# From the token mixer to the FFN in a streaming encoder trunk: another way to the mean square of the residual sum

## The chip, the cores and the metric

One Trainium2 chip, all eight cores, in two dies of four. Every core runs the same program on its own 128 prompt tokens, 4 halo tokens ahead of them and 16 sample tokens (T = 148 columns), with all weights streamed from HBM. The cores don't talk to each other. The metric is the device time of the slowest core in microseconds.

## What is computed

The reference is one layer of a trunk for two request groups. Cut to what the change touches:

```python
cs = jax.nn.silu(c); ada = cs @ w_ada + b_ada
sh1, sc1, gt1, sh2, sc2, gt2 = jnp.split(ada[:, None, :], 6, axis=-1)
h = rmsnorm(x, g_pre_mix) * (1.0 + sc1) + sh1
m = token_mixer(h, ...)                     # ends in (ga * y_a + gb * y_b) @ w_o
x = x + gt1 * rmsnorm(m, g_post_mix)        # the residual sum, x1 below
h = rmsnorm(x, g_pre_ffn) * (1.0 + sc2) + sh2
gate, val = jnp.split(h @ w_up, 2, axis=-1) # gate goes through a causal conv of width 3
ff = (silu(causal_dwconv(gate)) * val) @ w_down
x = x + gt2 * rmsnorm(ff, g_post_ffn)
```

rmsnorm(x) divides by the root of the mean of x*x over the 1024 channels, plus eps, and multiplies with a gain per channel.

## The kernel before

Channels lie on the partitions: X, M and Z are [128, 8, 148], with channel 128k + p at [p, k]. All matrix products are float32, and each float32 matmul stands in the trace as two MATMUL records. Products are numbered n = 4 to 67. Products 22 to 25 project branch B and 26 to 29 branch A, 30 to 33 (N_O) are the output projection and 34 to 55 (N_UP) the up projection, gate and value in turn. The rest is the down projection. Product n has 256 output channels and writes PSUM bank n % 4.

Each engine has its program written out by hand. TensorE runs product(n), and after it the steps listed for n (steps[n]). ScalarE and VectorE have the same loop over n with steps of their own. Semaphores order the engines.

Weights come in units of 1 MB (128 x 2048) through a ring of seven slots, raw_weights. SP issues the loads in the order of LOADS, and load number n is held until the unit of load n - 7 has been used. Units 16 to 23 of w_ada carry the last third of the adaLN product: shift2 and gain2. ADA_LATE says behind which product each is used.

Between the layers the following happens. ScalarE squares products 30 to 33 (L645) and writes them times gain1 into M (L614). TensorE sums the squares with a matrix of ones (mixer_squares, L1348). ScalarE makes the reciprocal root rstd (model_rstd, L585 and L586). VectorE makes x1 = X + M * rstd for three pairs of channel blocks and GpSimd for the fourth (x1_piece, L285 and L286). ScalarE squares x1 (L596), TensorE sums (x1_squares, L1366), and the second rstd follows. Meanwhile VectorE and GpSimd multiply x1 by scale2 (times_scale2, L291), and VectorE copies the adaLN rows (L740) and, after their transposes (ada_columns), adds the biases (L745). It then multiplies by the second rstd (L966), adds shift2 (L968) and masks the halo (L970) for each half of the channels. Product 34 waits for the first half ("h2", 1) and in its middle for the second.

Some lines that belong to other stages and are named below: L277 and L381 are GpSimd's subtractions in the prefix stage. L720 is a small VectorE step there. L887 takes the last attention level, and the semaphore "taken" counts these. L904 and L905 make K and Q times their decays, and TensorE's L1310 transposes the first. L909 grows the states. L1047 multiplies a value product with its gate, and L652 copies a gate product.

## Time and profile before

| | |
|---|---|
| time, median of 3 | 462.62 us (462.45 to 463.2) |
| profiled execution, span of its slowest core (7) | 471.1 us |
| spans of cores 0, 1, 2, 3 | 463.7, 464.6, 463.1, 462.6 us |
| spans of cores 4, 5, 6, 7 | 470.7, 469.4, 470.5, 471.1 us |
| TensorE busy, slowest core | 434.1 us, 92% |
| VectorE, ScalarE, GpSimd busy | 42%, 29%, 11% |
| HBM read | 96.60 MB |

The profile takes one execution. In it the cores of one die had a lower granted TensorE clock than the others, so the rows below are read from core 3 of the other die, unless they say otherwise. Time is counted from the start of the core's span. MATMUL records overlap: each lasts about 0.29 us with 148 columns, while one starts every 0.126 us. "Idle before" is the time in which the engine had nothing to do ahead of the record, with what ended it. In the windows PEclk is the mean granted clock of TensorE as a share of 2.4 GHz.

### The profile page before, as it was taken

Reading aid. Unit: us, or ns where it says so; the run is one execution under the profiler, and the core shown is the slowest. Engines: PE = TensorE matmul, PEld = TensorE weight load, DVE = VectorE, ACT = ScalarE, POOL = GpSimd, SP = SyncE. Lnnn points to the kernel's source line nnn. Section 1 sums busy time; section 2 is a strip of 40 time slices with the busy share of each in tenths; the row PEclk is TensorE's granted clock in tenths of the full one; section 3 lists DMA queues with packets and bytes.
Section 4 is the critical chain, followed back from the end, with each engine's and each line's share of the span. In section 5 each row is a group of like instructions: output and inputs, shape, how many; then the busy total and the mean of one; then the engine's idle time right before and its main releaser. Section 6 shows DMA issues by size and latency. Waiting matters only on the chain.

```text
span 471.1 us, 7325 instructions; the slowest of 8 cores (462.6 to 471.1 us)
## 1 busy us (share of the span) xinstructions
PE 434.1 (92%) x3024; PEld 396.0 (84%) x3024; DVE 199.5 (42%) x439; ACT 134.5 (29%) x273; POOL 54.1 (11%) x41
## 2 busy tenths in 40 slices
PE   0579799999999999999999999969999999999993
PEld 0458596876788899999999997749999999999992
DVE  2756865769676625574512330072132232210002
ACT  1420436354653535303443401231110110111111
POOL 1141433543332000000000000020000000000000
PEclk9959798999999999899999899998899999899998
DMA  7997939398240025635654466999977766667201
GB/s 215 335 342 237 330 144 293 129 301 303 86 156 0 0 90 186 248 115 181 246 191 177 181 237 222 314 330 336 352 242 247 266 232 232 231 213 250 101 1 51
DMA packets 15296, 98.25 MB, mean 209 GB/s; under 512 B 1952, under 2 KB 2080, under 8 KB 4512
## 3 DMA queue, kind: packets, MB, share of 16 engines
q1 hardware_dynamic: 15264, 97.79, 61.0%
q8 instruction: 24, 0.39, 0.3%
q14 instruction: 8, 0.07, 0.1%
HBM read 96.60 MB, written 1.18 MB: 208 GB/s over the span
## 4 chain that ended last, share of the span: by engine, by line
PE 87%; DVE 8%; issue 2%; DMA 1%; ACT 1%; SPq 0%; ACTq 0%; DVEq 0%
PE p_products L1216 54%; PE p_products L1158 17%; PE p_products L1112 3%; PE p L1078 3%; DMA sb_param_cols<-cols 1%; PE p L1182 1%; PE p L1294 1%; DVE sb_modulations L720 1%; PE p L1140 1%; PE p L1101 1%; PE p L1091 1%; PE p L1301 1%; PE p L1348 1%; DVE sb_lb_rows L691 1%; PE p L1174 1%
## 5 line engine op out<-in xcount | busy, mean ns | idle before, releaser
L1216 PE MATMUL p_products<-sb_middle,sb_raw_weights 128*128 128x148 f32 x1280 | 174.8, 301 | 2.6 <-DVE sb_middle L970 2.6
L1216 PEld LDWEIGHTS p_products<-sb_middle,sb_raw_weights 128*128 128x128 f32 x1280 | 172.3, 200 | 3.0 <-DVE sb_middle L970 2.8
L1158 PE MATMUL p_products<-sb_weight_halves,sb_h_prefix_halves 128*128 128x512 f32 x336 | 81.5, 400 | 0.0
L1158 PEld LDWEIGHTS p_products<-sb_weight_halves,sb_h_prefix_halves 128*128 128x128 f32 x336 | 63.4, 192 | 16.6 <-issue 3.7
L1216 PE MATMUL p_products<-sb_hidden,sb_raw_weights 128*128 128x148 f32 x352 | 46.6, 296 | 0.0
L1216 PEld LDWEIGHTS p_products<-sb_hidden,sb_raw_weights 128*128 128x128 f32 x352 | 46.2, 196 | 0.0
L1038 DVE TENSOR_SCALAR sb_gate_conv<-sb_gate_with_history,sb_param_cols 128x148 f32<-128x148 f32 x22 | 5.5, 295 | 48.5 <-ACT sb_gate_with_history L652 48.5
L652 ACT ACTIVATE sb_gate_with_history<-p_products 128x296 f32<-128x296 f32 x11 | 4.6, 418 | 67.6 <-PE p_products L1216 67.6
L1112 PEld LDWEIGHTS p_products<-sb_middle,sb_raw_weights 128*128 128x128 f32 x128 | 21.1, 234 | 3.0 <-issue 2.2
L1112 PE MATMUL p_products<-sb_middle,sb_raw_weights 128*128 128x148 f32 x128 | 22.7, 342 | 0.0
L1061 DVE TENSOR_TENSOR sb_middle<-sb_middle,sb_rstd 128x592 f32<-128x592 f32 x2 | 1.5, 772 | 49.7 <-ACT sb_middle L614 49.7
L1140 PE MATMUL p<-sb_squares,sb_constants 128*128 128x128 f32 (+1 forms) x58 | 9.7, 317 | 13.4 <-ACT sb_squares L428 13.4
L1140 PEld LDWEIGHTS p<-sb_squares,sb_constants 128*128 128x128 f32 x58 | 9.1, 223 | 13.9 <-issue 13.6
L397 POOL TENSOR_TENSOR sb_squares<-sb_squares 128x512 f32<-128x512 f32 (+2 forms) x15 | 16.7, 1113 | 28.5 <-ACT sb_squares L428 27.7
L1216 PEld LDWEIGHTS p_products<-sb_merged,sb_raw_weights 128*128 128x128 f32 x128 | 16.5, 192 | 3.8 <-issue 2.5
L1216 PE MATMUL p_products<-sb_merged,sb_raw_weights 128*128 128x148 f32 x128 | 17.4, 294 | 1.1 <-DVE sb_merged L1024 1.1
L381 POOL TENSOR_TENSOR sb_h_prefix_halves<-sb_x_prefix,sb_h_prefix_halves 128x1024 fp32r<-128x1024 f32 x6 | 14.4, 2406 | 24.6 <-ACT sb_h_prefix_halves L446 24.6
L769 DVE TENSOR_SCALAR sb_x_prefix<-sb_x_prefix,sb_modulations 128x128 f32<-128x128 f32 x48 | 17.1, 427 | 0.2
L1078 PE MATMUL p<-sb_raw_weights,sb_silu_c 128*32 128x512 f32 x128 | 16.1, 624 | 0.0
L285 POOL TENSOR_TENSOR sb_middle<-sb_middle,sb_rstd 128x296 f32<-128x296 f32 x1 | 0.8, 819 | 130.6 <-ACT sb_rstd L586 130.6
L277 POOL TENSOR_TENSOR sb_weight_halves<-sb_raw_weights,sb_weight_halves 128x2048 fp32r<-128x2048 f32 x3 | 13.6, 4530 | 18.5 <-ACT sb_weight_halves L264 18.5
L1101 PEld LDWEIGHTS p<-sb_constants,sb_ada_rows 128*128 128x128 f32 x32 | 4.6, 207 | 13.1 <-DVE sb_ada_rows L714 13.1
(226 smaller groups left out, 483.9 us busy)
## 6 DMA issues: line engine op xcount, KB each, us to landing
sb_raw_weights<-w_main SPq DMA_DIRECT2D x52, 1024.0 KB, 6.4
sb_raw_weights<-w_ada SPq DMA_DIRECT2D x24, 1024.0 KB, 11.1
sb_raw_weights<-w_down SPq DMA_DIRECT2D x8, 1024.0 KB, 6.1
sb_x_prefix<-x_prefix SPq DMA_DIRECT2D x7, 512.0 KB, 11.8
sb_raw_weights<-w_down SPq DMA_DIRECT2D x4, 768.0 KB, 5.0
sb_x_own<-x_own SPq DMA_DIRECT2D x1, 592.0 KB, 6.0
y<-sb_middle SPq DMA_DIRECT2D x2, 296.0 KB, 2.2
sb_constants<-const SPq DMA_DIRECT2D x1, 442.0 KB, 7.5
```

What stands on the lines that cost most here:

```text
L277: eng.tensor_tensor(halves[:, m, 1], unit(m), f32(halves[:, m, 0]), ALU.subtract).then_inc(sem(low_name(m)), 1)
L381: pool.tensor_tensor(hp[:, j % 2, 1], xp[:, j % X_SLOTS], f32(hp[:, j % 2, 0]), ALU.subtract) \
L397: last = pool.tensor_tensor(sq[:, 0:half, 0:P], sq[:, 0:half, 0:P], sq[:, half:2 * half, 0:P], ALU.add)
L691: link(dve.reciprocal(a, e))
L769: last = dve.tensor_scalar(x[:, k], x[:, k], scale1[:, k, 0:1], shift1[:, k, 0:1], ALU.mult, ALU.add)
L1038: last = dve.tensor_scalar(y[:, a], u, ffn_w[:, w, f:f + 1], None, ALU.mult)
L1078: last = pe.matmul(p6[COND * j:COND * (j + 1), :], silu_c[:, k, :], raw[:, n % RAW_SLOTS, j * 512:(j + 1) * 512], start=(k == 0), stop=(k ...
L1101: last = pe.matmul(p7[:, 2 * half:2 * half + 2], ada_rows[:, half * P:(half + 1) * P], group_rows, start=True, stop=True)
L1112: last = pe.matmul(pz[:, m // 2, m % 2 * T:(m % 2 + 1) * T], unit(a // 2)[:, at:at + P], M[:, a, :], start=opens, stop=opens, skip_group_c ...
L1140: last = pe.matmul(p4[:, 0:n], ones, sq[:, k, 0:n], start=(k == 0), stop=(k == KD - 1 or q >= 3))
L1158: last = pe.matmul(pz[:, bank, :], hp[:, j % 2, a, k, :], halves[:, k // 2, b, at:at + HW], start=(q == 0 and k == 0), stop=(q == 2 and k ...
L1216: last = pe.matmul(pz[:, bank, i * T:(i + 1) * T], unit(m)[:, at:at + P], moving[:, k0 + k, :], start=start, stop=stop, skip_group_check=n ...
```

## The change

With r the first reciprocal root, the sum of x1*x1 over the channels is the sum of X*X, plus 2 r times the sum of X*M, plus r*r times the sum of M*M. So the three sums can be made without r. GpSimd makes X*X and adds its eight blocks after the last attention level (x_sq). VectorE makes M*M and X*M for each pair of blocks after each of products 30 to 33 (pair_products), and adds the two blocks for the first three pairs. TensorE sums them over partitions into p5 (cross_sums). VectorE combines the three with r in five operations on 148 columns (mean_square_x1), and ScalarE makes the second root. VectorE makes all four x1 pairs, and the normalised x1 (x1_norm). ScalarE applies scale2 and shift2 per block of 128 channels (Identity, two instructions a block). TensorE runs products 34 and 35 together, block by block (first_up_products). The halo columns are masked in the gate rows, once a gate product, instead of in M. The eight adaLN units are used after products 27, 29, 30, 31 and 32, none after 33, and their loads move to match. The second adaLN round is taken by VectorE ahead of the last pair's products.

```diff
-ADA_LATE = {N_O: (16, 17), N_O + 1: (18,), N_O + 2: (19, 20), N_O + 3: (21, 22, 23)}
+ADA_LATE = {N_PA + 1: (16, 17), N_PA + 3: (18, 19), N_O: (20, 21), N_O + 1: (22,), N_O + 2: (23,)}
...
-    [("ada", a) for a in range(KD, 2 * KD)] + [("main", m) for m in range(SPLIT, U_O)]
-for _m in range(U_O, N_UNITS):
-    LOADS += [("main", _m)] + [("ada", a) for a in ADA_LATE.get(N_O + _m - U_O, ())]
+    [("ada", a) for a in range(KD, 2 * KD)]
+LAST_OF = {U_PA: N_PA + 1, U_PA + 1: N_PA + 3, **{U_O + i: N_O + i for i in range(4)}}
+for _m in range(SPLIT, N_UNITS):
+    LOADS += [("main", _m)] + [("ada", a) for a in ADA_LATE.get(LAST_OF.get(_m), ())]
...
+        x_sq = sb(mix, "x_squares", [P, KD, T])
+        mm = sb(mix, "mm_products", [P, 2, T])
+        xm = sb(mix, "xm_products", [P, 2, T])
+        pair_sums = sb(mix, "mm_xm_sums", [P, 3, 2, T])
+        ms_x1 = sb(mix, "mean_square_x1", [P, 2, T])
...
-                pool.wait_ge(sem("post_rstd"), 1)
-                pool.wait_ge(sem(f"bank{(N_UP - 1) % 4}"), (N_UP - 1) // 4 + 1)
-                x1_piece(pool, link, 3).then_inc(sem("x1_pool"), 1)
...
-                times_scale2(pool, 1).then_inc(sem("scaled_pool"), 1)
+                pool.wait_ge(sem("taken"), LEVELS + 1)
+                link(pool.tensor_tensor(x_sq[:, :, :], X[:, :, :], X[:, :, :], ALU.mult))
+                for half in (4, 2, 1):
+                    last = pool.tensor_tensor(x_sq[:, 0:half], x_sq[:, 0:half], x_sq[:, half:2 * half], ALU.add)
+                    if half > 1:
+                        link(last)
+                last.then_inc(sem("x_sq"), 1)
...
-                    model_rstd(1)
+                    act.wait_ge(sem("ms_x1"), 1)
+                    link(act.activation(rstd[:, 1, :], ms_x1[:, 0], ACT.Ln, scale=1.0 / D, bias=eps[:, :]))
+                    act.activation(rstd[:, 1, :], rstd[:, 1, :], ACT.Exp, scale=-0.5).then_inc(sem("post_rstd"), 1)
+                    act.wait_ge(sem("shift2"), 1)
+                    for k in range(KD):
+                        act.wait_ge(sem("x1_norm"), k // 2 + 1)
+                        for tokens, c in ((SAMP, 1), (PROMPT, 0)):
+                            last = act.activation(M[:, k, tokens], M[:, k, tokens], ACT.Identity, scale=scale2[:, k, c:c + 1],
+                                                  bias=shift2[:, k, c:c + 1])
+                        last.then_inc(sem("h2"), 1)
...
                     dve.wait_ge(sem("post_rstd"), 1)
-                    for i in range(3):
-                        x1_piece(dve, link, i).then_inc(sem("x1"), 1)
-                    dve.wait_ge(sem("x1"), 3)
-                    keep_ada_rows(2)
-                    link(times_scale2(dve, 0))
-                    ada_round(2)
-                    dve.wait_ge(sem("post_rstd"), 2)
-                    for half in range(2):
-                        ks = slice(4 * half, 4 * half + 4)
-                        h = M[:, ks]
-                        if half:
-                            dve.wait_ge(sem("scaled_pool"), 1)
-                        link(dve.tensor_tensor(h, h, rstd[:, 1, :].unsqueeze(1).to_broadcast([P, 4, T]), ALU.mult))
-                        for part, c in per_stream(h):
-                            last = dve.tensor_tensor(part, part, shift2[:, ks, c:c + 1].to_broadcast([P, 4, part.shape[2]]), ALU.add)
-                        link(last)
-                        dve.tensor_scalar(M[:, ks, HALO_T], M[:, ks, HALO_T], halo_mask, None, ALU.mult).then_inc(sem("h2"), 1)
+                    x1_piece(0)
+                    mean_square_x1()
+                    x1_piece(1)
+                    x1_norm(0)
+                    x1_piece(2)
+                    x1_norm(1)
+                    x1_piece(3)
+                    x1_norm(2)
+                    x1_norm(3)
                     dve.wait_ge(sem("ada_read"), 2)
                     dve.tensor_tensor(gain2, gain2, gains("g_post_ffn"), ALU.mult).then_inc(sem("gain2"), 1)
+
+                def pair_products(i):
+
+                    n = N_O + i
+                    ks = slice(2 * i, 2 * i + 2)
+                    dve.wait_ge(sem(f"bank{n % 4}"), n // 4 + 1)
+                    if i:
+                        dve.wait_ge(sem("pair_summed"), i)
+                    dve.tensor_tensor(mm[:, :], M[:, ks], M[:, ks], ALU.mult).then_inc(sem("pair_product"), 1)
+                    dve.tensor_tensor(xm[:, :], M[:, ks], X[:, ks], ALU.mult).then_inc(sem("pair_product"), 1)
+                    if i < 3:
+                        dve.wait_ge(sem("pair_product"), 2 * i + 1)
+                        dve.tensor_tensor(pair_sums[:, i, 0], mm[:, 0], mm[:, 1], ALU.add)
+                        dve.wait_ge(sem("pair_product"), 2 * i + 2)
+                        dve.tensor_tensor(pair_sums[:, i, 1], xm[:, 0], xm[:, 1], ALU.add).then_inc(sem("pair_summed"), 1)
+
+                def x1_piece(i):
+
+                    ks = slice(2 * i, 2 * i + 2)
+                    link(dve.tensor_tensor(M[:, ks], M[:, ks], rstd[:, 0, :].unsqueeze(1).to_broadcast([P, 2, T]), ALU.mult))
+                    dve.tensor_tensor(X[:, ks], X[:, ks], M[:, ks], ALU.add).then_inc(sem("x1"), 1)
+
+                def x1_norm(i):
+
+                    ks = slice(2 * i, 2 * i + 2)
+                    if i == 0:
+                        dve.wait_ge(sem("post_rstd"), 2)
+                    dve.wait_ge(sem("x1"), i + 1)
+                    dve.tensor_tensor(M[:, ks], X[:, ks], rstd[:, 1, :].unsqueeze(1).to_broadcast([P, 2, T]), ALU.mult) \
+                        .then_inc(sem("x1_norm"), 1)
+
+                def mean_square_x1():
+
+                    r, a, b = rstd[:, 0, :], ms_x1[:, 0], ms_x1[:, 1]
+                    dve.wait_ge(sem("cross_ms"), 1)
+                    link(dve.tensor_tensor(a, p5[:, T:2 * T], r, ALU.mult))
+                    link(dve.scalar_tensor_tensor(b, p5[:, 2 * T:3 * T], 2.0, a, ALU.mult, ALU.add))
+                    link(dve.tensor_tensor(b, b, r, ALU.mult))
+                    link(dve.tensor_tensor(b, p5[:, 0:T], b, ALU.add))
+                    dve.tensor_scalar(a, b, 0.0, None, ALU.max).then_inc(sem("ms_x1"), 1)
+
+                def second_round():
+
+                    ada_round(2)
+                    dve.wait_ge(sem("ada_read"), 2)
+                    dve.sem_inc(sem("shift2"), 1)
                 steps = {n: [] for n in range(len(PRODUCTS))}
                 steps[5] += [own_logf]
@@ -1022,14 +1056,19 @@
                         dve.tensor_tensor(g, pair(n), g, ALU.mult).then_inc(sem(f"bank{bank}"), 1)
                         dve.wait_ge(sem(f"bank{bank}"), n // 4 + 1)
                         dve.tensor_tensor(z, z, g, ALU.add).then_inc(sem("merged"), 1)
-                    elif n == N_UP - 1:
-                        for b in range(4):
...
+                    elif N_O <= n < N_UP:
+                        if n == N_UP - 1:
+                            second_round()
+                        pair_products(n - N_O)
+                        if n == N_UP - 2:
+                            keep_ada_rows(2)
                     elif N_UP <= n < N_DOWN:
                         i, is_val = divmod(n - N_UP, 2)
                         y = Y[:, i % 2]
...
                             dve.wait_ge(sem(f"bank{bank}"), n // 4 + 1)
+                            halo = Gs[:, 2 * i:2 * i + 2, 2 + LS:2 + SH]
+                            link(dve.tensor_scalar(halo, halo, halo_mask, None, ALU.mult))
...
+                def first_up_products():
+
+                    for n in (N_UP, N_UP + 1):
+                        weights_in(pe, PRODUCTS[n][0])
+                        pe.wait_ge(sem(f"bank{n % 4}"), n // 4)
+                    for k in range(KD):
+                        pe.wait_ge(sem("h2"), k + 1)
+                        for n in (N_UP, N_UP + 1):
+                            for i in range(2):
+                                at = k * 256 + i * P
+                                opens = k == 0 and i == 0
+                                last = pe.matmul(pz[:, n % 4, i * T:(i + 1) * T], unit(PRODUCTS[n][0])[:, at:at + P], M[:, k, :],
+                                                 start=opens, stop=opens, skip_group_check=not opens)
+                            if k == KD - 1:
+                                last.then_inc(sem("product"), 1)
...
-                            if n == N_UP and i == 0 and k == KD // 2:
-                                pe.wait_ge(sem("h2"), 2)
...
+                def cross_sums(i):
+
+                    if i == 0:
+                        pe.wait_ge(sem("x_sq"), 1)
+                        pe.wait_ge(sem("readout"), 1)
+                        pe.matmul(p5[:, 0:T], ones, x_sq[:, 0], start=True, stop=True)
+                    if i < 3:
+                        pe.wait_ge(sem("pair_summed"), i + 1)
+                        for c in range(2):
+                            pe.matmul(p5[:, (c + 1) * T:(c + 2) * T], ones, pair_sums[:, i, c], start=False, stop=False,
+                                      skip_group_check=True)
+                    else:
+                        for c, src in enumerate((mm, xm)):
+                            pe.wait_ge(sem("pair_product"), 2 * i + c + 1)
+                            for k in range(2):
+                                last = pe.matmul(p5[:, (c + 1) * T:(c + 2) * T], ones, src[:, k], start=False, stop=False,
+                                                 skip_group_check=True)
+                        last.then_inc(sem("cross_ms"), 1)
...
+                    steps[N_O + 1 + i] += [lambda i=i: cross_sums(i)] if i < 2 else []
...
-                steps[N_UP - 1] += [lambda: mixer_squares(3)]
...
-                steps[N_UP - 1] += [x1_squares, lambda: ada_columns(2)]
+                steps[N_UP - 1] += [lambda: ada_columns(2), lambda: mixer_squares(3), lambda: cross_sums(2), lambda: cross_sums(3)]
...
-                before = {N_PB: ("bank3", 3), N_PA: ("readout", 1), N_O: ("merged", 4), N_UP: ("h2", 1)}
+                before = {N_PB: ("bank3", 3), N_PA: ("readout", 1), N_O: ("merged", 4)}
...
-                    product(n)
+                    if n == N_UP:
+                        first_up_products()
+                    elif n != N_UP + 1:
+                        product(n)
```

## Rows read from the trace of the kernel before

**Rows 1.** The list of cores: the two dies.
```profile
die 0 (median of its cores): 463.4 us, clock 0.957
die 1 (median of its cores): 470.6 us, clock 0.938
```

**Rows 2.** TensorE's timeline, core 3: start us, us, engine, line, operation [idle before <-releaser].
```profile
281.40 4.29 PE L1216 MATMUL p_products<-sb_merged,sb_raw_weights 128*128 128x148 f32 x32 [1.06 <-DVE sb_merged L1024]
...
303.91 1.44 PE L1348 MATMUL p<-sb_branch_gates,sb_constants 128*128 128x148 f32 x8
305.29 2.78 PE L1078 MATMUL p<-sb_raw_weights,sb_silu_c 128*32 128x512 f32 x24
308.98 2.56 PE L1366 MATMUL p<-sb_branch_gates,sb_constants 128*128 128x148 f32 x16 [0.91 <-ACT sb_branch_gates L596]
...
314.57 1.55 PE L1216 MATMUL p_products<-sb_middle,sb_raw_weights 128*128 128x148 f32 x8 [2.60 <-DVE sb_middle L970]
316.40 3.84 PE L1216 MATMUL p_products<-sb_middle,sb_raw_weights 128*128 128x148 f32 x19 [0.28 <-DVE sb_middle L970]
```

**Rows 3.** ScalarE's timeline, core 3, after product 33.
```profile
304.11 0.42 ACT L645 ACTIVATE sb_branch_gates<-p_products 128x296 f32<-128x296 f32 x1 [5.31 <-PE p_products L1216]
304.43 0.96 ACT L614 ACTIVATE sb_middle<-p_products,sb_modulations 128x16 f32<-128x16 f32 x4
305.39 0.38 ACT L585 ACTIVATE sb_rstd<-p,sb_eps 128x148 f32<-128x148 f32 x1
```

**Rows 4.** VectorE's timeline, core 3, between the layers.
```profile
305.48 0.19 DVE L951 TENSOR_SCALAR sb_gate_with_history<-sb_param_cols 128x44 f32<-128x44 f32 x1 [24.13 <-ACT sb_middle L614]
306.24 1.11 DVE L285 TENSOR_TENSOR sb_middle<-sb_middle,sb_rstd 128x296 f32<-128x296 f32 x1 [0.57 <-ACT sb_rstd L586]
...
308.27 0.45 DVE L285 TENSOR_TENSOR sb_middle<-sb_middle,sb_rstd 128x296 f32<-128x296 f32 x1
...
312.30 0.38 DVE L745 TENSOR_TENSOR sb_modulations<-p,sb_param_cols 128x16 f32<-128x16 f32 x2
```

**Rows 5.** The chain that ended last, core 3, down products: start us, us, what.
```profile
423.62 11.07 PE p_products L1216 x88
```

**Rows 6.** Windows of core 3: us, busy by engine, PEclk, DMA share, GB/s.
```profile
290.00:300.00 10.00, 10.00 (x80) 7.42 (x79) 0.00 (x0) 2.55 (x10) 0.00 (x0) 1.00 1.02 316
```

**Rows 7.** VectorE's timeline, core 3, at the last level.
```profile
232.25 0.45 DVE L887 COPY_PREDICATED sb_attention_own<-sb_constants,p 128x256 f32<-128x256 uint32 x1 [0.26 <-DVE sb_branch_gates L993]
233.04 0.78 DVE L904 TENSOR_TENSOR sb_own_logf_steps<-sb_k,sb_decay_to_end 128x592 f32<-128x592 f32 x1 [0.34 <-ACT sb_decay_from_start L561]
```

**Rows 8.** TensorE's timeline, core 3, there.
```profile
234.84 0.60 PE L1310 MATMUL p<-sb_constants,sb_own_logf_steps 128*128 128x128 f32 x4
```

**Rows 9.** GpSimd's timeline, core 3, prefix stage.
```profile
21.42 4.52 POOL L277 TENSOR_TENSOR sb_weight_halves<-sb_raw_weights,sb_weight_halves 128x2048 fp32r<-128x2048 f32 x1 [11.79 <-ACT sb_weight_halves L264]
...
88.36 2.41 POOL L381 TENSOR_TENSOR sb_h_prefix_halves<-sb_x_prefix,sb_h_prefix_halves 128x1024 fp32r<-128x1024 f32 x1 [2.79 <-ACT sb_h_prefix_halves L446]
```

**Rows 10.** VectorE's timeline, core 3, beside the first of these.
```profile
23.10 2.87 DVE L720 TENSOR_SCALAR sb_modulations<-sb_modulations,sb_param_cols 128x2 f32<-128x2 f32 x1
```

**Rows 11.** Two lines' instructions, core 3: count, ns min/median/max, first and last start, forms.
```profile
L720 DVE TENSOR_SCALAR sb_modulations<-sb_modulations,sb_param_cols x8: 228/230/2869, 23.1 to 62.0; 128x2 f32<-128x2 f32 x8
...
L909 DVE SCALAR_TENSOR_TENSOR sb_state_before_own<-sb_state_before_halo,sb_decay_from_start,p x4: 343/343/348, 242.0 to 242.8; 128x128 f32<-128x128 f32 x4
```

**Rows 12.** VectorE's timeline, core 3, where product 35's result is used.
```profile
324.93 0.47 DVE L1047 TENSOR_TENSOR sb_hidden<-p_products,sb_gate_conv 128x296 f32<-128x296 f32 x1 [1.69 <-PE p_products L1216]
```

**Rows 13.** The same two events in the timeline of core 5.
```profile
306.42 0.42 ACT L645 ACTIVATE sb_branch_gates<-p_products 128x296 f32<-128x296 f32 x1 [5.31 <-PE p_products L1216]
...
326.06 0.47 DVE L1047 TENSOR_TENSOR sb_hidden<-p_products,sb_gate_conv 128x296 f32<-128x296 f32 x1 [1.69 <-PE p_products L1216]
```

**Rows 14.** Windows of core 3 behind the hole.
```profile
314.00:320.00 6.00, 5.15 (x27) 4.79 (x28) 2.32 (x7) 0.00 (x0) 0.00 (x0) 0.72 1.02 343
328.00:343.00 15.00, 15.00 (x101) 15.00 (x101) 4.10 (x13) 1.74 (x4) 0.00 (x0) 0.82 0.95 320
```

33 lines of the change are left out of this document (3 added, 30 removed).

## The prediction

> **What bounds the kernel now.** I read the list of cores first, to choose a core. The changes touch all eight alike, so one core is enough. I take core 3, whose 462.6 us is beside the 462.62 us median. Cores 4 to 7 ran at a lower mean clock [rows 1], so a term worked out on core 3 is added to the median as it is. Times below are core 3's.
>
> Then TensorE's timeline from the output projection (products 30 to 33) to the up projection [rows 2]. The reader is to see that TensorE is the bound: apart from 1.06 us of waiting for the merge before product 30, it works without a break until 303.91. Then comes the hole between the layers: squares, three adaLN units (305.29), squares of x1, transposes, and the first up product at 314.57, which stops again until 316.40. After 316.40 nothing but matmuls follows. Any TensorE work put ahead of 303.91 costs its full length. Any time taken out of the hole is a full gain.
>
> Last, what fills the hole: ScalarE's square, four scaled copies, Ln and Exp [rows 3], then VectorE's chain, whose first step is slow beside GpSimd [rows 4].
>
> **Ahead of the hole.** I count from t = 0 at 304.11, where ScalarE sees product 33 [rows 3].
>
> A pass (one 128x128 by 128x148 record; a float32 matmul makes two) costs 11.07/88 = 0.126 us [rows 5]. adaLN units 21 to 23 stand inside the hole now, 2.78 us for 24 passes [rows 2], where they hide behind the first reciprocal root and x1. The change puts all eight units before the end of product 33. That is +2.78. The new sums of x*x, m*m and x*m for the first two pairs are 6 + 4 passes between products, 10 x 0.126 = +1.26. Units 18 and 19 now follow product 29, just where TensorE waited 1.06 us for the merge. Their two thirds of 2.78, 1.85 us, cover it: -1.06. Sum +2.98.
>
> The weights must keep up. A 1 MB unit takes about 3.3 us at the 316 GB/s of the busy stretch [rows 6]. In a schedule by hand, with the ring of seven slots freed in the new order, adaLN 20 to 23 start 7 to 10 us sooner than now. Main units 27 to 29 land 2 to 2.5 us before their products, and both first up units are in place some 8 us ahead of need. So I charge 0. Each of the eight adaLN units is a load on SP's queue and is held there until its slot is free. The order of consumption is the order of loading, so none waits for a later one. The three output stores of the mixer stay behind the load of the first up unit.
>
> **The squares of x on GpSimd.** This is the term I would most easily have left out. They start at the last "taken", when the copy of 232.25 ends (0.45 us) plus a semaphore, about 232.9. VectorE starts K times decay (L904) at 233.04 and TensorE takes up the transposes of its result at 234.84 [rows 7, 8]. So GpSimd starts first, by some 0.15 us. How long: 128x1024 with two inputs took 2.41 us [rows 9], so 128x1184 takes about 2.79, until 235.65. What this does to a VectorE instruction: L720, 0.23 us at the median of 8, took 2.87 us from 23.10 [rows 10, 11], while GpSimd's 4.52 us instruction ran from 21.42 to 25.94 [rows 9]. VectorE ended 0.03 after it. L285 in the hole shows the same: GpSimd's own x1 step is in flight and VectorE's takes 1.11 instead of 0.45 [rows 4]. So VectorE is blocked, not slowed in proportion. L904 has 0.78 us to do, of which 0.12 can run before the block (0.45 needs 0.33 more after it in L285). It ends at 235.65 + 0.66 = 236.3, and the transposes start at 236.35, not 234.84: +1.5. Bounds: 0, if VectorE gets in first, and 1.6. I take 1.5. The later products are back to back, so it isn't won back. A lone factor from L285 (1.11/0.45 = 2.4 times) would give 1.9 us for L904, an end at 234.95 and +0.15. The Trainium skill (SBUF — State Buffer, Who interferes with whom) says that VectorE with two SBUF inputs and GpSimd reading SBUF share one port pair as an exclusive lock, and whichever starts first holds it for the whole instruction. By that rule the price is 1.5; by the factor, 0.15. The trace agrees with the rule (0.03 us after 25.94).
>
> **The hole itself.** Now, product 35's result is used at t = 20.82 on core 3, and at 326.06 - 306.42 = 19.64 on core 5 [rows 3, 12, 13]. The 1.18 us are TensorE's clock: on core 3 the mean grant is 0.72 from 314 to 320, which is 1.2 GHz for 6 x 0.28/0.5 = 3.4 us [rows 14].
>
> After: TensorE does the last m squares and the adaLN transposes until t = 1.3. VectorE's two adaLN sections (0.2 each) [rows 4] start at 0.95, and they stand in front of the products of the fourth pair. Those start at 1.45 instead of at 1.3 when the copies end (305.39) [rows 3], and take 0.45 and 0.39 in sequence [rows 4]: 2.3. Their four passes take 0.5 and some 0.3 to drain and signal: 3.1. VectorE meanwhile copies the history and makes the first x1 pair without GpSimd beside it (0.2 + 0.9) [rows 4], t = 3.4. So that, not the sum, starts the five 148-column operations. The nearest row is 0.343 for 128x128 from PSUM [rows 11]. With 148 columns and a link, 0.37 each, 1.85: 5.25. Bounds 0.25 to 0.45 each, 1.25 to 2.25. Ln and Exp take 0.85 to VectorE's start (305.39 to 306.24) [rows 3, 4]: 6.1. The first normalised pair takes 0.45, and two ScalarE scalings half of 0.96 plus 0.1 [rows 3]: 7.25. There TensorE starts both up products. ScalarE gives one k each 0.5 to 0.9 us, and TensorE uses one each 8 x 0.126 = 1.0, so it doesn't wait again. 64 passes are 8.06, plus 0.35: 15.65 at full clock. TensorE was idle from about 3 to 7.25, longer than either idle piece of today (0.91 and 2.60) [rows 2]. So the clock should fall again, and now all of the 3.4 us lies on work. The price is 0.7 to 1.7; I take 1.35 (now 1.18): 17.0. Against 20.82 that is -3.8.
>
> **Small ones at 0.** The halo mask moves from 2 operations of 0.25 in the chain to 11 on VectorE's gate rows. VectorE has 2 us or more to spare in a pair of up products. The second adaLN copy moves behind the third pair's products, under product 33. GpSimd has no work left in the hole.
>
> **Sum.** +2.98 + 1.5 - 3.8 = +0.7 us. On 462.62: 463.3 us. The error of my terms together is about 0.9, so 462.4 to 464.2 is this case's own range.
>
> **Rivals.**
> A (0.44): as summed, 463.3.
> B (0.20): GpSimd's squares don't hold L904, since VectorE starts first. For it: the lead is only 0.15 us. Against: it is the same on each core I looked at. 463.3 - 1.5 = 461.8.
> C (0.15): the stretch at a granted clock of 0.82 from 328 to 343 [rows 14] gets shorter or goes. For it: DMA is at 0.95 there, and with adaLN's weights loaded earlier DMA is saturated only until about 322. Against: DMA at 1.02 from 290 to 300 went with a clock of 1.00 [rows 6]. The whole stretch is worth 15 x 0.18 = 2.7, so 460.6 to 462.3.
> D (0.10), slower: a second such stretch comes before the hole, where TensorE and DMA are now busy together from about 280. Its price is 2.7 at 15 us, so 466.0. From about 1.3 us of stretch on (0.23 us) the sum is slower by more than 0.2%. Against: DMA and TensorE were both full from 290 on without it. By the Trainium skill (TensorE: Matmul & The Clock Gate, Part 1: The HAM clock gate), a peak-current limiter takes a die to 13/16 of the clock once three cores run dense matmuls and keeps it there while the load lasts. The trace agrees with the level and not with the holding: the grant was back at 1.00 while the matmuls went on.
> E (0.06): the clock doesn't fall after the hole: -1.35, 461.9.
> F (0.05): units 27 to 29 land late. Their cover is 2 to 2.5 us, so 15% less bandwidth over six units eats it: 464.5 and up.
>
> **How the numbers follow.** About 0.2%, 0.92 us, is what a measurement of this kernel can tell: faster is below 461.7, slower above 463.55. A gives 0.01 faster, 0.29 same, 0.14 slower; B 0.10, 0.10, 0; C 0.13, 0.02, 0; D 0, 0, 0.10; E 0.02, 0.04, 0; F 0, 0, 0.05. Sums: 0.26, 0.45, 0.29. The range 460.6 to 465.0 leaves out part of C and D and the tail of F.
>
> **What would show it.** L904's counterpart at 2.9 to 3.3 us instead of 0.78, and TensorE idle 1.5 us before the transposes at 234.8. No idle time before product 30, and product 33's end 4.5 us later. The up products start 7.25 us after it, with no second stop. The two x1 steps take 0.45 each, not 1.11 and 0.97. One stretch at 1.2 GHz after the hole, and one near 0.81. I am wrong if L904 keeps its 0.78 us, if the five operations take over 2.3 us, or if TensorE waits for weights before product 33.

## The result, and the profile after

| | before | after |
|---|---|---|
| time, median of 4 runs | 462.74 us (462.45 to 463.2) | 465.17 us |
| ratio after / before | | 1.0048, 95% interval 1.0031 to 1.0064 |
| profiled execution, span of its slowest core | | 463.4 us (its time: 465.21) |

The change makes the kernel slower by 0.48%, 2.2 us. That is beyond the 0.2% that can be told from no change. The prediction was worked out on 462.62 us, the median of three runs; on that base the ratio gives 464.8, 0.2 us below the upper end of my range, while the 465.17 of the table lies 0.17 above it. (One of the four runs after, at 488.18 us, was disturbed and is left out of the ratio, but not out of the 465.17; without it the median is 465.13.)

The list of cores of after answers to [rows 1]:

```profile
core 0: 460.6 us, clock 0.962
core 1: 463.4 us, clock 0.966
core 2: 462.3 us, clock 0.965
core 3: 460.4 us, clock 0.973
...
die 0 (median of its cores): 461.5 us, clock 0.966
die 1 (median of its cores): 461.9 us, clock 0.966
```

Now both dies run alike, and core 3, on which the whole prediction was worked out, has the highest clock of the eight. TensorE's timeline of core 3 after, for [rows 2]:

```profile
276.80 1.92 PE L1117 MATMUL p<-sb_raw_weights,sb_silu_c 128*32 128x512 f32 x16
278.66 4.29 PE L1269 MATMUL p_products<-sb_readout,sb_raw_weights 128*128 128x148 f32 x32
282.88 1.92 PE L1117 MATMUL p<-sb_raw_weights,sb_silu_c 128*32 128x512 f32 x16
284.73 4.29 PE L1269 MATMUL p_products<-sb_merged,sb_raw_weights 128*128 128x148 f32 x32
...
303.52 4.29 PE L1269 MATMUL p_products<-sb_merged,sb_raw_weights 128*128 128x148 f32 x32
...
310.52 0.67 PE L1428 MATMUL p<-sb_xm_products,sb_constants 128*128 128x148 f32 x4
315.34 9.96 PE L1237 MATMUL p_products<-sb_middle,sb_raw_weights 128*128 128x148 f32 x64 [4.16 <-ACT sb_middle L591]
```

The merge wait before product 30 (284.73) is gone, as predicted. The hole is one piece of 4.16 us. ScalarE's timeline there, for [rows 3], and VectorE's, for [rows 4]:

```profile
307.85 0.42 ACT L641 ACTIVATE sb_branch_gates<-p_products 128x296 f32<-128x296 f32 x1 [4.96 <-PE p_products L1269]
...
313.04 0.42 ACT L585 ACTIVATE sb_rstd<-sb_mean_square_x,sb_eps 128x148 f32<-128x148 f32 x1 [3.01 <-DVE sb_mean_square_x L1000]
...
314.41 5.54 ACT L591 ACTIVATE sb_middle<-sb_middle,sb_modulations 128x16 f32<-128x16 f32 x16 [0.59 <-DVE sb_middle L989]
324.84 0.42 ACT L648 ACTIVATE sb_gate_with_history<-p_products 128x296 f32<-128x296 f32 x1 [4.88 <-PE p_products L1237]
```

```profile
309.39 0.47 DVE L969 TENSOR_TENSOR sb_mm_products<-sb_middle 128x296 f32<-128x296 f32 x1 [0.21 <-DVE sb_modulations L741]
...
311.40 0.30 DVE L996 TENSOR_TENSOR sb_mean_square_x<-p,sb_rstd 128x148 f32<-128x148 f32 x1
311.74 0.31 DVE L997 SCALAR_TENSOR_TENSOR sb_mean_square_x<-p,sb_mean_square_x 128x148 f32<-128x148 f32 x1
...
312.77 0.24 DVE L1000 TENSOR_SCALAR sb_mean_square_x<-sb_mean_square_x 128x148 f32<-128x148 f32 x1
```

With t = 0 at 307.85, the last pair's products start at 1.54 (forecast 1.45), the five operations take 311.40 to 313.01, 1.61 us (forecast 1.85), TensorE restarts at 7.49 (7.25) and the first up products are read at 16.99 (17.0). The 16.99 is ScalarE's copy of product 34; product 35, whose result the 17.0 meant, ends with it, since the two are interleaved. The hole on core 3 is close to what I said it would be.

At the last level, core 3 after (VectorE, then GpSimd, then TensorE), for [rows 7] and [rows 8]:

```profile
232.69 2.58 DVE L900 TENSOR_TENSOR sb_own_logf_steps<-sb_k,sb_decay_to_end 128x592 f32<-128x592 f32 x1 [0.34 <-ACT sb_decay_from_start L555]
```

```profile
232.49 2.16 POOL L402 TENSOR_TENSOR sb_x_squares<-sb_x_own 128x1184 f32<-128x1184 f32 x1 [53.40 <-DVEq L896]
```

```profile
235.34 0.66 PE L1363 MATMUL p<-sb_constants,sb_own_logf_steps 128*128 128x128 f32 x4 [0.68 <-DVE sb_own_logf_steps L900]
```

GpSimd starts 0.20 us ahead of VectorE, and VectorE's step ends 0.62 us after GpSimd's. So VectorE is held up as I forecast (this is called the block below), with 2.16 us instead of 2.79 for GpSimd's instruction.

**Where the time came from.** I cut each core's span at three events: the start of the last "taken" copy (near 231), ScalarE's square of product 33, and its copy of product 36. S1 lies between the first two, S2 (the hole and the first up products) between the second and third, S3 is what follows. The table has experiment 1 (the kernel before once more, without the low clock of [rows 14]) beside after.

| us | S1, cores 0 to 7 | mean | S2, cores 0 to 7 | mean | S3 |
|---|---|---|---|---|---|
| before | 73.5, 71.9 on seven | 72.08 | 25.3, 24.9, 26.7, 26.7, 24.8, 25.2, 24.8, 25.0 | 25.42 | 131.0 |
| after | 77.7, 78.1, 78.9, 75.9, 78.9, 77.6, 77.6, 78.6 | 77.91 | 22.3, 22.3, 21.5, 21.5, 21.5, 22.1, 22.1, 21.5 | 21.85 | 131.0 |

The hole gives back 3.57 us, and the stretch ahead of it costs 5.83, not 4.48 (my 2.98 + 1.5). Against the 71.9 of seven cores before, core 3 pays 4.08 and seven cores 5.7 to 7.0. What is on those and not on core 3 is in two views of core 1. First its windows (columns as in [rows 6]):

```profile
250.00:260.00 10.00, 10.00 (x70) 10.00 (x70) 2.09 (x8) 2.32 (x6) 0.00 (x0) 0.83 0.44 169
...
295.00:305.00 10.00, 10.00 (x82) 8.37 (x80) 1.54 (x5) 2.54 (x10) 0.00 (x0) 1.00 1.01 337
```

In the first, TensorE is busy throughout at a mean grant of 0.83, which is 3.4 us at 1.2 GHz (10 x 0.17 / 0.5). I call this the fall of the clock near 250. In the same window core 1 of experiment 1 and core 3 of after have 1.00. TensorE's timeline of core 1 shows what this does, and the other loss:

```profile
249.51 0.36 PE L1383 MATMUL p<-sb_own_logf_steps,sb_state_before_halo 128*128 128x4 f32 x2
249.74 5.95 PE L1269 MATMUL p_products<-sb_middle,sb_raw_weights 128*128 128x148 f32 x32
...
304.35 1.06 PE L1117 MATMUL p<-sb_raw_weights,sb_silu_c 128*32 128x512 f32 x8
305.81 4.29 PE L1269 MATMUL p_products<-sb_merged,sb_raw_weights 128*128 128x148 f32 x32 [0.39 <-DMA sb_raw_weights<-w_main]
```

The product at 249.74 takes 5.95 us for its usual 4.27 to 4.29. And product 33 waits for its weights.

### The profile page after: what moved, and what is told of

It is laid out like the page before. It is cut to its first block, busy times and chain, and to the rows that moved or that the text cites. A ratio compares the mean times of both kernels' runs of the same rounds, so it can differ in the third digit from the quotient of the medians.

```text
span 463.4 us, 7376 instructions; the slowest of 8 cores (460.2 to 463.4 us)
## 1 busy us (share of the span) xinstructions
PE 423.8 (91%) x3030; PEld 384.4 (83%) x3030; DVE 208.5 (45%) x465; ACT 138.0 (30%) x285; POOL 56.8 (12%) x41
## 4 chain that ended last, share of the span: by engine, by line
PE 78%; DVE 9%; DMA 5%; ACT 4%; issue 2%; POOL 1%; SPq 0%; ACTq 0%; DVEq 0%
PE p_products L1269 48%; PE p_products L1197 12%; DMA sb_raw_weights<-w_main 3%; PE p_products L1151 3%; PE p_products L1237 2%; PE p L1179 2%; PE p L1117 2%; DVE sb_modulations L716 2%; PE p L1221 1%; DMA sb_param_cols<-cols 1%; PE p L1347 1%; PE p L1140 1%; PE p L1130 1%; POOL sb_squares L390 1%; PE p L1354 1%
## 5 line engine op out<-in xcount | busy, mean ns | idle before, releaser
L1269 PE MATMUL p_products<-sb_middle,sb_raw_weights 128*128 128x148 f32 x1216 | 158.1, 291 | 0.0
L1269 PEld LDWEIGHTS p_products<-sb_middle,sb_raw_weights 128*128 128x128 f32 x1216 | 155.7, 192 | 0.2
L1197 PE MATMUL p_products<-sb_weight_halves,sb_h_prefix_halves 128*128 128x512 f32 x336 | 80.1, 394 | 0.0
L1197 PEld LDWEIGHTS p_products<-sb_weight_halves,sb_h_prefix_halves 128*128 128x128 f32 x336 | 62.2, 188 | 16.2 <-issue 3.4
L1269 PE MATMUL p_products<-sb_hidden,sb_raw_weights 128*128 128x148 f32 x352 | 44.9, 289 | 0.0
L1269 PEld LDWEIGHTS p_products<-sb_hidden,sb_raw_weights 128*128 128x128 f32 x352 | 44.6, 190 | 0.0
L1071 DVE TENSOR_SCALAR sb_gate_with_history<-sb_gate_with_history,sb_constants 128x8 f32<-128x8 f32 x11 | 2.5, 231 | 46.2 <-ACT sb_gate_with_history L648 46.2
L1151 PEld LDWEIGHTS p_products<-sb_middle,sb_raw_weights 128*128 128x128 f32 x128 | 19.3, 216 | 3.3 <-issue 1.6
L1151 PE MATMUL p_products<-sb_middle,sb_raw_weights 128*128 128x148 f32 x128 | 20.9, 324 | 0.0
L1140 PE MATMUL p<-sb_constants,sb_ada_rows 128*128 128x2 f32 x32 | 5.4, 272 | 12.4 <-DVE sb_ada_rows L710 12.4
L477 ACT ACTIVATE sb_gate_softplus<-p_products 128x296 f32<-128x296 f32 x12 | 5.0, 415 | 37.0 <-PE p_products L1269 37.0
```

What stands on the lines that cost most here:

```text
L1140: last = pe.matmul(p7[:, 2 * half:2 * half + 2], ada_rows[:, half * P:(half + 1) * P], group_rows, start=True, stop=True)
L1151: last = pe.matmul(pz[:, m // 2, m % 2 * T:(m % 2 + 1) * T], unit(a // 2)[:, at:at + P], M[:, a, :], start=opens, stop=opens, skip_group_c ...
L1197: last = pe.matmul(pz[:, bank, :], hp[:, j % 2, a, k, :], halves[:, k // 2, b, at:at + HW], start=(q == 0 and k == 0), stop=(q == 2 and k ...
L1269: last = pe.matmul(pz[:, bank, i * T:(i + 1) * T], unit(m)[:, at:at + P], moving[:, k0 + k, :], start=start, stop=stop, skip_group_check=n ...
```

## The experiments

**Set one: which part costs what.** My theory: the hole gives what was forecast, and the excess lies ahead of it, in the block (GpSimd's squares holding up VectorE) and what it sets off, and in late weights. The rivals: the 0.81 stretches of the first profile belong to the kernel, so that their absence hides the cost; the squares do no harm; moving the adaLN units is cheap.

**Experiment 1**, the kernel before, unchanged.

> The kernel before, unchanged, for a second profile: in the one shown so far the cores of one die had a lower clock and core 3 had two stretches at a granted clock of 0.81. The profile of the changed kernel has none of these on any core. Theory 1 (these stretches belong to that execution, not to the kernel): no stretch at 0.81 here, spans of 459 to 461.5 us, TensorE reaches the end of product 33 about 3 us earlier than in the first profile (t near 301). Theory 2 (the change removed them): a stretch of 15 us at 0.81 near 191 and near 328 on each core of a die, spans of 462.5 to 464.6 us.

Measured: 463.41 us. The windows of its core 3 show no grant near 0.81, and S3 is 131.0 on all cores, where core 3 of the first profile had 133.4. S1 and S2 repeat it (71.87 and a median of 25.07, against 71.86 and 25.11). Its cores:

```profile
core 0: 460.2 us, clock 0.970
...
core 3: 461.4 us, clock 0.964
...
core 6: 457.1 us, clock 0.973
core 7: 459.8 us, clock 0.973
```

So the kernel runs without the stretch on which rivals C and D rested; it came with that execution. The spans of one program differ by 4.3 us between cores, and the slowest makes the time.

**Experiment 2**, after, with the squares behind VectorE's decay products.

```diff
-                pool.wait_ge(sem("taken"), LEVELS + 1)
+                pool.wait_ge(sem("decayed"), 2)
```

> The changed kernel, but GpSimd's squares of x wait until VectorE has made both products with the decays (the semaphore decayed at 2) instead of only for the last level. Theory A (the squares hold VectorE's L900, TensorE loses 0.68 to 0.8 us before the transposes, and this shift also moves the sparse readout matmuls into the place where the clock falls to 1.2 GHz near 250, 1.7 us): L900 back at 0.78 us, no idle time before L1363, 0.8 to 2.4 us less than the changed kernel, so 0.0 to +1.4 us against the kernel before. Rival B (the stall is won back later, the loss is all in weights that arrive late and in the adaLN units put ahead of the hole): the time stays at +2.2 us against the kernel before.

Measured: VectorE on core 1:

```profile
232.00 0.77 DVE L900 TENSOR_TENSOR sb_own_logf_steps<-sb_k,sb_decay_to_end 128x592 f32<-128x592 f32 x1 [0.35 <-ACT sb_decay_from_start L555]
```

TensorE has no idle time at the transposes, and only core 0 has the fall of the clock near 250. S1 is 75.04 on cores 1, 2, 5 and 6, more where weights come late (up to 76.8 on core 4), and 78.05 on core 0 with both. The one time to compare with is 465.84 us, too little for a ratio. What the sections say: S1 without the block, the fall of the clock and late weights is 75.04, +3.17 on 71.87. My sum for this was +2.98. The block adds 0.91 (75.95 on core 3 of after).

**Experiment 3**, before, with the squares alone. GpSimd makes X*X and its block sums where after makes them, and nothing uses them.

```diff
+                pool.wait_ge(sem("taken"), LEVELS + 1)
+                link(pool.tensor_tensor(x_sq[:, :, :], X[:, :, :], X[:, :, :], ALU.mult))
+                for half in (4, 2, 1):
+                    link(pool.tensor_tensor(x_sq[:, 0:half], x_sq[:, 0:half], x_sq[:, half:2 * half], ALU.add))
+                pool.sem_inc(sem("x_sq"), 1)
```

> The kernel before with GpSimd's squares of x and their three additions at the same place as in the changed kernel; nobody uses their result. Theory A: VectorE's L904 at 2.6 us, TensorE idle 0.7 us before the transposes, then the clock at 1.2 GHz for one stretch near 250: +0.8 us where the clock doesn't fall and +2.5 us where it does, so +0.8 to +2.5 for the slowest core. Rival B: within 0.3 us of the kernel before.

Measured: ratio 1.0041 (0.9978 to 1.0104), which doesn't separate it from no change; the sections do. S1 is 74.43 to 74.45 on all eight cores, +2.57; S2 is 25.1 to 25.3. TensorE's timeline and windows of core 3:

```profile
234.56 0.66 PE L1317 MATMUL p<-sb_constants,sb_own_logf_steps 128*128 128x128 f32 x4 [0.68 <-DVE sb_own_logf_steps L910]
```

```profile
248.00:252.00 4.00, 4.00 (x25) 4.00 (x25) 2.46 (x9) 0.14 (x1) 0.00 (x0) 0.72 0.56 229
```

With 0.91 for the block, 1.66 is left, and that is the clock: 3.4 us at half speed cost 1.7. All eight cores have it, starting between 248 and 252; in experiment 1 one has. So in this execution the squares on GpSimd cost every core not 0.9 but 2.6 us.

**Experiment 4**, before, with the adaLN units and loads moved as in after, alone (ADA_LATE and LOADS of the diff above).

> The kernel before with only the adaLN units 16 to 23 and their loads moved as in the changed kernel. By my sum the three units come out of the hole, where they were hidden, and cost 2.78 us ahead of it, and the wait for the merge (1.06 us) goes: +1.7 us at full cover of the weights. TensorE's idle time in the hole grows, so the clock falls at least as it did. If the weights also arrive late, as on 4 of 8 cores in the changed kernel (0.2 to 1.5 us), then +2.0 to +3.2 us. Rival (the hole's idle time is all that matters and the early units fill idle TensorE time elsewhere): within 0.5 us of the kernel before.

Measured: ratio 1.0131 (1.0078 to 1.0183), some 6 us and more than the 3.2 that I had allowed. TensorE on core 5, which waits for no weights:

```profile
303.45 1.44 PE L1349 MATMUL p<-sb_branch_gates,sb_constants 128*128 128x148 f32 x8
308.50 3.58 PE L1367 MATMUL p<-sb_branch_gates,sb_constants 128*128 128x148 f32 x16 [3.61 <-ACT sb_branch_gates L597]
```

S1 there is 73.78, +1.91 (my terms: 2.78 - 1.06 = 1.72). The hole gets nothing back: its first idle piece is 3.61 us instead of 0.91 [rows 2], since 2.78 us of work is gone from it. The mean of S2 even rises by 0.8, to 26.22, because the x1 squares now run at 1.2 GHz (3.58 us instead of 2.56). Seven of eight cores wait for weights, 0.2 to 1.5 us at a time and 0.5 to 2.6 us in all; two cores have the fall near 250. So the mean of S1 is 75.68, +3.6 on experiment 1. The slowest core of the profiled execution, moreover, began S1 some 5 us later than the others, and why is open. So moving the units is the dearest part of the change. What is left of experiment 2 for the new sums, by difference and not measured alone, is 3.17 - 1.91 = 1.26, which is what I said.

**Set two: can each cost be taken off?** All on one chip, with a common before.

**Experiment 5**, after, with the squares in eight pieces.

```diff
-                link(pool.tensor_tensor(x_sq[:, :, :], X[:, :, :], X[:, :, :], ALU.mult))
+                for k in range(KD):
+                    last = pool.tensor_tensor(x_sq[:, k], X[:, k], X[:, k], ALU.mult)
+                link(last)
```

> The changed kernel, with GpSimd's one instruction for the squares of x (128x1184, 2.16 us) cut into eight of 128x148. The profile so far: VectorE's L900 lasts 2.58 us instead of 0.78 and TensorE idles 0.68 us at its consumer, after which the clock falls near 250 (3.4 us at 1.2 GHz, 1.66 us lost) on 7 of 8 cores; from the last level to product 33 the changed kernel takes 75.95 us on the one core with neither clock fall nor late weights. Theory (GpSimd holds VectorE for the length of an instruction, not for the work): L900 at 0.8 to 1.5 us, no idle time at L1363, no clock fall near 250 on most cores, 75.0 us from the last level to product 33 on cores without late weights. Rival (they share the port by bandwidth): L900 stays near 2.5 us and the idle time too.

Measured: ratio 1.0022 (0.9992 to 1.0051). GpSimd and VectorE on core 0:

```profile
231.56 4.24 POOL L403 TENSOR_TENSOR sb_x_squares<-sb_x_own 128x148 f32<-128x148 f32 x8 [53.40 <-DVEq L898]
```

```profile
231.76 0.86 DVE L902 TENSOR_TENSOR sb_own_logf_steps<-sb_k,sb_decay_to_end 128x592 f32<-128x592 f32 x1 [0.34 <-ACT sb_decay_from_start L557]
232.54 1.00 DVE L903 TENSOR_TENSOR sb_own_logf_steps<-sb_q,sb_decay_from_start 128x592 f32<-128x592 f32 x1
```

GpSimd is busy for twice as long (4.24 us for 2.16) over the whole of both VectorE steps, and they lose 0.08 and 0.22 us. No core has idle time at the transposes, and the clock falls near 250 on one core instead of seven. So it isn't GpSimd's load that holds VectorE but the length of its single instruction. S1 is 75.04 on cores 0, 2 and 7; on four others TensorE waits 0.4 to 1.3 us for weights. The gain is read from the sections; the ratio by itself doesn't separate this kernel from after.

**Experiment 6**, experiment 5 with the adaLN units spread over more products, the loads to match.

```diff
-ADA_LATE = {N_PA + 1: (16, 17), N_PA + 3: (18, 19), N_O: (20, 21), N_O + 1: (22,), N_O + 2: (23,)}
+ADA_LATE = {N_PB + 1: (16,), N_PB + 3: (17,), N_PA + 1: (18,), N_PA + 3: (19, 20), N_O: (21,), N_O + 1: (22,), N_O + 2: (23,)}
```

> e5 with the adaLN units spread over products 23, 25, 27, 29 (two), 30, 31 and 32, and their loads with them. Theory (in the changed kernel eight units of 1 MB with 0.93 us of TensorE work each come within 25 us, faster than the loads, so weights are late by 0.2 to 1.4 us on 4 of 8 cores): no wait for weights before product 33 on any core, 75.0 us from the last level to product 33 on all of them, the slowest core 1 to 1.5 us better than in e5. Rival (the waits come from other cores' traffic or the output stores): the waits stay on about half of the cores.

Measured: ratio 0.9997 (0.9967 to 1.0028). No core waits for weights. S1 is 75.71 on five cores and 77.38 where the clock falls, which is 0.67 above the 75.04 of experiment 5. Those 0.67 us I had not expected. TensorE's timelines of core 0, first experiment 5 and then experiment 6, show where they lie:

```profile
274.97 1.92 PE L1119 MATMUL p<-sb_raw_weights,sb_silu_c 128*32 128x512 f32 x16
276.82 4.29 PE L1271 MATMUL p_products<-sb_readout,sb_raw_weights 128*128 128x148 f32 x32
```

```profile
266.78 4.29 PE L1271 MATMUL p_products<-sb_conv_out,sb_raw_weights 128*128 128x148 f32 x32
271.00 1.06 PE L1119 MATMUL p<-sb_raw_weights,sb_silu_c 128*32 128x512 f32 x8
272.00 4.29 PE L1271 MATMUL p_products<-sb_readout,sb_raw_weights 128*128 128x148 f32 x32
```

From start to start, two adaLN units take 1.85 us and one takes 1.00, so a unit by itself costs 0.14 more than half a pair. 32 passes of products between adaLN units take 4.22 us, and in a row of products 4.03 (64 passes take 8.06 from 262.79 on in experiment 5), 0.19 less. Experiment 6 has seven groups of adaLN units where experiment 5 has five: 2 x (0.14 + 0.19) = 0.66. So it is the changes between the two kinds of matmul that cost; why they do isn't shown. The slowest core of the profiled execution, 462.0 us, isn't better than the 461.2 of experiment 5, where I had expected 1 to 1.5 us.

**Experiment 7**, experiment 6 with units 22 and 23 back in the hole, behind the last sums, and VectorE's second round between its steps there.

```diff
-ADA_LATE = {N_PB + 1: (16,), N_PB + 3: (17,), N_PA + 1: (18,), N_PA + 3: (19, 20), N_O: (21,), N_O + 1: (22,), N_O + 2: (23,)}
+ADA_LATE = {N_PB + 1: (16,), N_PB + 3: (17,), N_PA + 1: (18,), N_PA + 3: (19, 20), N_O: (21,), N_UP - 1: (22, 23)}
...
                     mean_square_x1()
-                    x1_piece(1)
+                    keep_ada_rows(2)
                     x1_norm(0)
+                    second_round()
+                    x1_piece(1)
...
-                steps[N_UP - 1] += [lambda: ada_columns(2), lambda: mixer_squares(3), lambda: cross_sums(2), lambda: cross_sums(3)]
+                steps[N_UP - 1] += [lambda: mixer_squares(3), lambda: cross_sums(2), lambda: cross_sums(3)]
+                steps[N_UP - 1] += [lambda a=a: ada(a) for a in ADA_LATE[N_UP - 1]] + [lambda: ada_columns(2)]
```

> e6 with adaLN units 22 and 23, their copy, transposes and biases put back into the hole, behind the last of the new sums. Theory (the hole's TensorE time is free, and work in it keeps the clock up): from the last level to product 33 73.2 us (e6 less 1.86), from product 33 to the copy of product 36 20.3 to 21.0 us (the changed kernel 21.52 with one stretch at 1.2 GHz, 22.1 with two), 3 us less than the kernel before on each core, 459.6 us. Rival (the adaLN chain becomes the last thing the scaling waits for): the second part grows to 22.5 us or more, and the sum is no better than e6.

Measured: 459.52 us, ratio 0.9911 (0.9880 to 0.9941): faster than before by 0.9%, and with that than after. TensorE on core 1, and the window behind the hole:

```profile
307.15 0.67 PE L1428 MATMUL p<-sb_xm_products,sb_constants 128*128 128x148 f32 x4
307.75 1.92 PE L1117 MATMUL p<-sb_raw_weights,sb_silu_c 128*32 128x512 f32 x16
310.48 0.66 PE L1167 MATMUL p<-sb_constants,sb_ada_rows 128*128 128x128 f32 x4 [0.81 <-DVE sb_ada_rows L738]
312.58 8.52 PE L1237 MATMUL p_products<-sb_middle,sb_raw_weights 128*128 128x148 f32 x64 [1.45 <-ACT sb_middle L593]
```

```profile
316.00:322.00 6.00, 6.00 (x50) 6.00 (x49) 0.84 (x4) 3.48 (x9) 0.00 (x0) 1.00 1.04 314
```

The 4.16 us of idle time has become 0.81 and 1.45. The clock stays at 1.00 on seven of eight cores, so the 64 up passes take 8.52 us instead of 9.96. S1 is 73.33, 1.71 less than 75.04 in spite of the 0.67; S2 is 20.46 against 21.52. Against experiment 6, S1 is 2.38 less: two single units with their changes of form, 2 x (1.00 + 0.19). So 1.86 us of work put into the hole costs nothing and brings another 1.06. On core 3 the clock falls near 250 and again behind the hole; its S1 is 75.00 and its S2 21.85.

**Experiment 8**, after, with products 34 and 35 in turn, product 34 following the blocks as they come.

```diff
+                            if n == N_UP and i == 0:
+                                pe.wait_ge(sem("h2"), k + 1)
...
-                    if n == N_UP:
-                        first_up_products()
-                    elif n != N_UP + 1:
-                        product(n)
+                    product(n)
```

> The changed kernel with products 34 and 35 one after the other; the first still follows the scaled blocks one by one. ScalarE makes a block each 0.69 us (5.54 us for eight), product 34's first half uses one each 0.25 us, so TensorE waits about 3 us more there at full clock. If the low clock falls into these waits, part of it is hidden. Theory (interleaving is worth what TensorE would wait for): from product 33 to the copy of product 36 22.2 to 24.0 us instead of 21.5 to 22.3. Rival (it is worth nothing, since the low clock makes TensorE the slower side anyway): within 0.3 us of the changed kernel.

Measured: 468.06 us in the only comparable run, so no ratio. In it S2 has a median of 24.3 us (23.2 to 24.7) against 21.80 of after; S1 as in after. Core 3:

```profile
312.00:318.00 6.00, 2.68 (x9) 2.06 (x9) 5.05 (x15) 4.36 (x13) 0.00 (x0) 0.61 1.00 351
318.00:324.00 6.00, 6.00 (x25) 5.47 (x25) 0.00 (x0) 1.92 (x6) 0.00 (x0) 0.53 0.96 324
315.30:320.60 5.30, 5.28 (x16) 4.12 (x17) 1.93 (x6) 4.62 (x14) 0.00 (x0) 0.50 1.01 348
```

So the interleaving is worth 2.5 us of the hole's 3.6 by the medians, 3.0 on core 3. Two things make it up. In turn, the first half of product 34 has to follow ScalarE's blocks: its 16 passes take 5.3 us (third window), two every 0.69 us, which is 5.54 / 8, where 16 back to back take 2.0 at full clock. The profile shows no idle time in this, but it is a wait of 3.3 us, the "second stop" that the interleaving was to avoid. And the stretch at 1.2 GHz is longer: the first two windows hold 10.3 us of it ((6 x 0.39 + 6 x 0.47) / 0.5), core 3 of after has 3.4. Most of the 10.3 lies on the hole and on those 16 passes, which the blocks pace at any clock; behind them 12 passes at 0.25 us instead of 0.126 cost 1.5, and in after the low clock costs 1.7. 3.3 + 1.5 - 1.7 = 3.1 us, with 3.0 measured. So the larger part is the wait for blocks, as forecast, and not the clock.

**Set three**, on another chip, where every profiled execution had stretches at a grant of 0.81 on all cores, of some 15 us on cores 0 to 3 and of 3 to 14 us on the others (mean clock 0.92, before at 481.05 us). Ratios and idle times hold there; sections of a few tenths don't.

**Experiment 9**, experiment 7 with the units in pairs.

```diff
-ADA_LATE = {N_PB + 1: (16,), N_PB + 3: (17,), N_PA + 1: (18,), N_PA + 3: (19, 20), N_O: (21,), N_UP - 1: (22, 23)}
+ADA_LATE = {N_PB + 3: (16, 17), N_PA + 3: (18, 19), N_O: (20, 21), N_UP - 1: (22, 23)}
```

> The kernel with two units in the hole (S1, last level to product 33, 73.33 us; S2, product 33 to the copy of product 36, 20.46 us), with the other six adaLN units in pairs behind products 25, 29 and 30 instead of one by one. Theory (spreading the units one by one cost 0.67 us in S1 against the changed kernel's grouping, 75.71 against 75.04, since each change between the adaLN form and the product form of a matmul costs some 0.2 to 0.3 us): S1 72.7 to 72.9 us, S2 unchanged, 0.5 us less in all, if no weights are late. Rival (the 0.67 us are something else, or the pairs bring late weights back): S1 73.3 or more on half of the cores.

Measured: ratio 0.9965 (0.9934 to 0.9996), still faster than before, with the same idle pieces, 0.81 and 1.45. S1 lies between 75.9 and 77.0 with low-clock stretches in it, so whether the 0.67 us of experiment 6 came back can't be read. The gain is smaller than experiment 7's 0.9911; the pairs and the chip changed together, so the cause stays open. The clock at 1.2 GHz is absent behind the hole on seven of eight cores, as in experiment 7.

**Experiment 10**, before, with the merge wait covered and nothing else.

```diff
-ADA_LATE = {N_O: (16, 17), N_O + 1: (18,), N_O + 2: (19, 20), N_O + 3: (21, 22, 23)}
+ADA_LATE = {N_PA + 3: (16, 17), N_O: (18,), N_O + 2: (19, 20), N_O + 3: (21, 22, 23)}
```

> The kernel before, with adaLN units 16 and 17 behind product 29 instead of 30 and unit 18 behind 30 instead of 31, nothing else. TensorE waits 1.06 us there for the merge, and two units (1.85 us) cover it. Theory: S1 70.8 us instead of 71.87, S2 unchanged at 24.8 to 25.3, so 1.06 us less on each core without the other parts of the change. Rival (the saved time comes back as a clock fall or as late weights): S1 71.5 us or more, or a stretch more at 1.2 GHz.

Measured: ratio 0.9969 (0.9944 to 0.9993), and the 1.06 us before product 30 is gone on all cores. Core 3:

```profile
282.40 1.99 PE L1079 MATMUL p<-sb_raw_weights,sb_silu_c 128*32 128x512 f32 x16
284.32 4.29 PE L1217 MATMUL p_products<-sb_merged,sb_raw_weights 128*128 128x148 f32 x32
```

0.31% is 1.5 us, with the forecast 1.06 inside the interval. This part of the change is a gain by itself. The 70.8 us that I expected for S1 can't be read under the low-clock stretches. Six of eight cores have the fall near 250, though TensorE's program ahead of it is that of before and GpSimd has no squares there. Before itself wasn't profiled on this chip.

**Experiment 11**, after, unchanged.

> The changed kernel once more, on the chip of the two above and against the same runs of the kernel before, so that the slowest core's part is seen twice. Theory: S1 75.95 us on a core with neither the clock fall near 250 nor late weights, 77.6 with the fall, up to 79 with late weights too; S2 21.5 or 22.1 us; +0.3 to +0.6% against the kernel before. Rival (the first measurement was a draw of the chip): within 0.2%.

Measured: ratio 1.0047 (1.0019 to 1.0074). The first result (1.0048) repeats on a chip whose clock was otherwise some 5% lower, so it doesn't hang on one chip.

## Where the prediction held and where it missed, step by step

The forecast was +0.7 us, with no change as the likeliest outcome. It is +2.2, and slower had 0.29. The 464.8 on the prediction's base is inside the range, but only just, and through costs ahead of the hole that the sum had at nothing; the room for them came from rivals, one of which (D) didn't happen. The means of the sections over the cores sum the change: S1 +5.83, S2 -3.57, S3 +0.02, the start of S1 -0.22: +2.1.

| step | forecast, us | measured, us | from |
|---|---|---|---|
| adaLN 21 to 23 out of the hole, merge wait covered | +1.72 | +1.91 | experiment 4, core 5 |
| sums, 10 passes | +1.26 | +1.26 | 3.17 - 1.91, by difference |
| squares' block | +1.5 | +0.91 | 75.95 - 75.04 |
| clock near 250 | none | +1.24 | 7 x 1.66 / 8, less 1.67 / 8 in before |
| late weights | 0 | +0.51 | S1 above 77.61 (core 3: 75.95), mean of 8 |
| hole | -3.8 | -3.57 | S2 |

The rows of S1 sum to 1.91 + 1.26 + 0.91 + 1.24 + 0.51 = 5.83. The late weights are what is left over, so that the sum closes proves nothing; but the waits for weights in the trace, 0.39, 1.14, 1.05 and 0.75 us on cores 1, 2, 4 and 7, have a mean of 0.42 over the eight.

**"One core is enough" failed.** On core 3 the change costs 4.08 and gives 3.6: +0.5, beside my +0.7. The other seven pay terms that core 3 doesn't have. The time is the slowest core's, and with effects that strike core by core one core's sum is too low. Nor was core 3 at the median of the time: the time lies some 2 us above the span of the slowest core (463.41 for 461.4, 465.21 for 463.4), so that its span of 462.6 was near 462.62 by chance.

**"+1.5" for the squares: mechanism right, size off, and its consequence missed.** What I mis-sized is GpSimd's instruction: 2.16 us, where scaling 128x1024 with two different inputs [rows 9] gave 2.79. TensorE's wait is 0.68 and S1 grows by 0.91. Rival B (no block) fell; experiments 2 and 3 show the block go and come with the instruction. What I missed altogether is that the shift brings a stretch at 1.2 GHz 15 us later, 1.66 us on seven of eight cores. "The later products are back to back, so it isn't won back" was true and not enough: I looked for slack behind the block and not at what TensorE does next. Ahead of the fall stand 2.6 us of small products, 24 records of 4 to 20 columns; [rows 14] show only the clock behind the hole. It could have been seen: in the first profile cores 4 and 5 have 1.2 GHz near 250. That the whole instruction brings the fall is shown as a matter of odds, and not on every chip. Outside set three, 21 cores of 24 have it with the instruction as placed in after (after 7, experiment 3 8, experiment 8 6), 11 of 56 without (before and experiment 4: two each, experiments 1, 2, 5 and 7: one each, experiment 6: three). In set three it is 5 of 8 with it (experiment 11) and 6 of 16 without (experiment 10 six, experiment 9 none), which separates nothing. So something else decides it as well, and what that is stays open. That the instruction acts by shifting those small products is argued; I didn't move them alone.

**"So I charge 0" for the weights failed.** This was a sign of being wrong that I had named, and it came. The cover of 2 to 2.5 us came from one rate on one core. The windows of core 3 from 285 to 295, after and then experiment 1, show the stretch that the moved loads fill:

```profile
285.00:295.00 10.00, 10.00 (x81) 8.41 (x81) 1.29 (x4) 1.27 (x5) 0.00 (x0) 1.00 0.99 316
285.00:295.00 10.00, 10.00 (x80) 7.42 (x80) 0.00 (x0) 2.54 (x10) 0.00 (x0) 1.00 0.73 216
```

After, all cores are at a DMA share of 0.98 to 1.01 there. Core 3 doesn't wait, however. Cores 2 and 4, which lose most, 1.3 us each, had 0.99 already in experiment 1, but so had core 6 (1.02), which doesn't wait either. So the share alone doesn't tell who waits. Four of eight cores waited in that execution, and seven of eight in experiment 4. I gave this rival (F) 0.05. It is a small cost on many cores rather than an unlikely large one. Experiment 6 takes it away by starting the units earlier still.

**Rivals C and D fell with their evidence.** Both rested on the 0.82 of [rows 14]. Neither after nor experiment 1 has it. I had taken a trait of one execution for a property of the kernel. The 0.25 of chance that they held, and the low end of the range, belonged elsewhere. **E** (no fall after the hole) didn't come in after; in experiment 7 it did, and S2 is 1.06 shorter there.

**The hole: right in mechanism and nearly in size.** Restart 7.49 for 7.25, results at 16.99 for 17.0, -3.57 for -3.8, one stretch at 1.2 GHz on four cores. On the other four there were two, which makes S2 22.1 to 22.3 instead of 21.5.

The forecast sum was nearly zero by construction of the change: 3.6 us from the hole bought with 2.8 us of TensorE work that had been hidden in it. Experiment 7 undoes two thirds of that purchase.

The Trainium skill (SBUF — State Buffer, Who interferes with whom) says that a VectorE instruction with two SBUF inputs and a GpSimd instruction that reads SBUF contend for a shared port pair, which is an exclusive lock. The trace agrees: 2.58 us for 0.78 beside one instruction, 0.86 beside eight.

## What to carry to other kernels

Work taken out of a hole on the bounding engine costs its full length; shorten the chain first, and leave in the hole whatever still fits beneath it. Cut GpSimd's elementwise steps into pieces when VectorE has a step with two SBUF inputs due beside them. Work out a sum on every core where weights or clock are near their limits, since the slowest core makes the time, and look on every core for stretches at a low clock that a shift may add or take away.

## What I had not expected of the hardware

- With a wait of 0.68 us in TensorE's program 15 us ahead of it, a drop to 1.2 GHz for 3.4 us near 250 is on 21 cores of 24, and without the wait on 11 of 56; on the chip of set three the two don't differ clearly.
- Eight squares of 128x148 take 4.24 us on GpSimd where one of 128x1184 takes 2.16, and yet cost VectorE 0.3 us instead of 3.1 over its two steps (0.86 + 1.00, and 2.58 + 2.03, against 0.77 + 0.77).
- 1.86 us of matmuls in a hole of 4.16 us keep the clock at 1.00 behind it on seven of eight cores (idle pieces of 0.81 and 1.45 us); without them all eight fell. Work in the hole is not enough by itself: before, with 2.78 us of adaLN matmuls in it and idle pieces of 0.91 and 2.60, all eight cores of experiment 1 fell too.
- A group of adaLN units between products costs 0.33 us more than the same units joined to another group, with no wait in the trace.
- The chip of set three granted 0.81 for stretches of 3 to 15 us on all cores in all three profiled executions, and the chip of set two never in four. The ratio of after to before was 1.0047 there, and 1.0048 in the first measurement, where the profile after had no such stretch.
